# A decoder layer on eight cores: adds for a reduce, another order in the first V chunk, Q1 normalised within the last V chunk

## The diff under test

It has three parts.

1. `x_sums`: one reduce over 8 blocks of 512 becomes three additions of halves (8 to 4, 4 to 2, 2 to 1 blocks), each a signal of xsum_ok (SUMS = 3).
2. The first V chunk. PE takes `early_columns(1)` ahead of block 3 instead of block 4, sums 2 and 3 one unit later, and the first late sum after unit 15 instead of 14; one late sum instead of two lies in the V chunk, the others follow in the K chunks, a place later each. SP loads x group 1 whole, then the four ada parts. ACT makes h_hi of group 1 whole, copies units 0 to 3, and squares then. DVE takes `x_sums(2)` with the first half of `scaled_lo(3)` ahead of unit 8 instead of unit 7, the second half ahead of unit 10, and `x_sums(3)` and shift 1 ahead of unit 12. The waits for stores go from DVE and ACT in part to SP, which sends unit 4 only after 0 to 3 have landed; ACT's h_hi of group 3 waits for four stores, then for three more.
3. Q1 (units 50, 51) is normalised at units 52 and 53 of the last V chunk; shift 4 is made after the split of chunk 5, its spread stands after unit 52, shift 5 and its spread after unit 55, and `whole` of units 52 and 53 behind them. The load of chunk 4's weights no longer waits for w_lo of chunk 3.

```diff
-    ROOTS_AFTER = {5: 0, 7: 1, 9: 2, 12: 3}
+    ROOTS_AFTER = {5: 0, 7: 1, 10: 2, 13: 3}
+    SUMS = 3
...
-    LATE_AT = {TOKENS - 3: (0, 0, DB), TOKENS - 2: (1, 0, DB)}
-    LATE_AT |= {n: (2 + k // 2, k % 2 * HB, k % 2 * HB + HB) for k, n in enumerate(halves[:2 * (LATES - 2)])}
-    LATE_SUM_AFTER = {n + 1: m for n, (m, start, stop) in LATE_AT.items() if stop == DB}
+    LATE_AT = {TOKENS - 3: (0, 0, DB)}
+    LATE_AT |= {n: (1 + k // 2, k % 2 * HB, k % 2 * HB + HB) for k, n in enumerate(halves[:2 * (LATES - 1)])}
+    LATE_SUM_AFTER = {n + (2 if n < TOKENS else 1): m for n, (m, start, stop) in LATE_AT.items() if stop == DB}
...
+    def normed_at(n):
+
+        n = n if n < SECOND_Q else n - TILES if n >= SECOND_Q + TILES else -1
+        return units[n] if n >= 0 and units[n].kind != "v" else None
...
         def stored(eng, u):
 
-            eng.wait_ge(done_out[u.n % 2], 16 * (u.n // 2))
+            if u.n >= PEND + 2:
+                eng.wait_ge(done_out[u.n % 2], 16 * (u.n // 2))
...
+                    if u.n == 4:
+                        for n in range(2):
+                            sp.wait_ge(done_out[n], 16 * 2)
+                    if PEND <= u.n < PEND + 2:
+                        sp.wait_ge(done_out[u.n % 2], 16 * (u.n // 2))
...
                 for half in range(2):
                     load_x(sp, 1, half)
-                    load_ada(ADA_BUFS + 2 * half)
-                    load_ada(ADA_BUFS + 2 * half + 1)
+                for n in range(ADA_BUFS, 2 * EARLY):
+                    load_ada(n)
...
-                    pool.wait_ge(w_lo_ok, (before + 1) * DB)
-                    pool.wait_ge(shift_ok, (before + 1) * DB)
                     if chunk == W_CHUNKS - 2:
                         pool.wait_ge(acc_ok, DB * (EARLY + LATES))
-                    elif chunk == W_CHUNKS - 1:
+                    else:
+                        pool.wait_ge(w_lo_ok, (before + 1) * DB)
+                        pool.wait_ge(shift_ok, (before + 1) * DB)
+                    if chunk > W_CHUNKS - 3:
...
+                for d in range(DB):
+                    scaled_hi(1, d)
+                for u in units[:4]:
+                    held(u)
                 for half in range(2):
-                    for d in range(half * HB, (half + 1) * HB):
-                        scaled_hi(1, d)
                     x_squares(1, half)
-                for u in units[:PEND - 1]:
+                for u in units[4:PEND - 1]:
                     held(u)
...
-                for n in range(PEND - 2, PEND):
-                    act.wait_ge(done_out[n % 2], 16 * (n // 2 + 1))
                 for d in range(DB):
+                    if d in (0, 4):
+                        for n in range(2):
+                            act.wait_ge(done_out[n], 16 * (2 if d == 0 else (PEND - n + 1) // 2))
                     scaled_hi(3, d)
...
-                    nc.vector.tensor_reduce(summed(g), squares_of(g), mybir.AxisListType.X, ALU.add).then_inc(xsum_ok, 1)
-                    dve.wait_ge(xsum_ok, g + 1)
+                    low, high = x_square(g, 0), x_square(g, 1)
+                    nc.vector.tensor_tensor(low, low, high, ALU.add).then_inc(xsum_ok, 1)
+                    dve.wait_ge(xsum_ok, SUMS * g + 1)
+                    nc.vector.tensor_tensor(low[:, 0:2], low[:, 0:2], low[:, 2:4], ALU.add).then_inc(xsum_ok, 1)
+                    dve.wait_ge(xsum_ok, SUMS * g + 2)
+                    nc.vector.tensor_tensor(summed(g), low[:, 0], low[:, 1], ALU.add).then_inc(xsum_ok, 1)
+                    dve.wait_ge(xsum_ok, SUMS * (g + 1))
...
-                    if u.n == PEND:
+                    if u.n == PEND + 1:
                         x_sums(2)
+                        for d in range(HB):
+                            scaled_lo(3, d)
                         roots(2)
-                    if u.n == 2 * GN + 2:
-                        for d in range(DB):
+                    if u.n == PEND + 3:
+                        for d in range(HB, DB):
                             scaled_lo(3, d)
+                    if u.n == 3 * GN:
                         x_sums(3)
+                        for blocks in (range(HB), range(HB, DB)):
+                            shifted(1, blocks)
                         roots(GROUPS - 1)
...
-                    if u.n == FIRST_Q - 1:
+                    if u.n == LAST_V - 1:
                         shifted(W_CHUNKS - 2, range(DB))
-                    if u.n == SECOND_Q:
+                    if u.n == LAST_V + TILES - 1:
                         shifted(W_CHUNKS - 1, range(DB))
+                        for v in units[LAST_V:LAST_V + TILES]:
+                            whole(v)
...
-                    if d == HB:
+                    if d == HB - 1:
                         early_columns(1)
...
-                    if u.last and u.chunk + 2 < W_CHUNKS:
+                    if u.last and u.chunk + 3 < W_CHUNKS:
                         spread_shift(u.chunk + 1)
-                    if u.n == LAST_V + 1:
-                        spread_shift(u.chunk)
-                    if u.n == LAST_V + 2:
+                    if u.n == LAST_V:
+                        spread_shift(W_CHUNKS - 2)
+                    if u.n == LAST_V + 3:
+                        spread_shift(W_CHUNKS - 1)
+                    normed = normed_at(u.n - 1)
+                    if normed:
+                        transposes(normed)
+                    if u.n == LAST_V + 4:
                         gates_and_lambda()
```

More of the change, by code:

```diff
@@ L674, in _ @@
                 for u in units[TOKENS - 1:]:
-                    before = units[u.n - 1]
                     if u.n == TOKENS:
@@ L680, in _ @@
                             split(u.chunk + 1, d)
-                    if u.kind != "v":
-                        if u.first:
-                            shift_copy(u.chunk)
-                        squares(u)
-                    if before.kind != "v":
+                    normed, before = normed_at(u.n), normed_at(u.n - 1)
+                    if normed:
+                        if normed.first:
+                            shift_copy(normed.chunk)
+                        squares(normed)
+                    if before:
                         gained(before)
-                    if u.n == LAST_V:
+                    if u.n == LAST_V + TILES + 1:
                         shift_copy(u.chunk)
-                    if u.kind != "v":
-                        deviations(u)
-                    if u.n == LAST_V + 3:
+                    if normed:
+                        deviations(normed)
+                    if u.n == LAST_V + 5:
                         act.wait_ge(lam_mm, 1)
@@ L910, in _ @@
                             split(u.chunk + 1, d)
-                    whole(u)
-                    if u.kind == "v":
+                    if u.n < TOKENS or u.n >= LAST_V + TILES:
+                        whole(u)
                         sum_late(u, slice(0, DB))
-                    else:
+                    normed = normed_at(u.n)
+                    if normed:
+                        whole(normed)
                         sum_late(u, slice(0, 2))
-                        sums(u)
+                        sums(normed)
                         sum_late(u, slice(2, 3))
-                        root_of_sums(u)
-                        scaled(u)
+                        root_of_sums(normed)
+                        scaled(normed)
                         sum_late(u, slice(3, HB))
-                    if u.kind != "q" and follows and u.tile == length - 5:
+                    if u.kind == "k" and u.tile == length - 5:
                         shifted(u.chunk + 1, range(HB))
-                    if u.kind != "q" and follows and u.tile == length - 4:
+                    if u.kind == "k" and u.tile == length - 4:
                         shifted(u.chunk + 1, range(HB, DB))
-                    if u.n == FIRST_Q - 1:
+                    if u.n == LAST_V - 1:
                         shifted(W_CHUNKS - 2, range(DB))
-                    if u.n == SECOND_Q:
+                    if u.n == LAST_V + TILES - 1:
                         shifted(W_CHUNKS - 1, range(DB))
-                    if u.n == LAST_V + 1:
+                        for v in units[LAST_V:LAST_V + TILES]:
+                            whole(v)
+                    if u.n == LAST_V + 3:
                         rest_of_modulation()
-                    if u.n == LAST_V + 3:
+                    if u.n == LAST_V + 5:
                         lambda_all()
@@ L974, in square_sums @@
                 def square_sums(g):
-                    pe.wait_ge(xsum_ok, g + 1)
+                    pe.wait_ge(xsum_ok, SUMS * (g + 1))
                     if g:
@@ L995, in gates_and_lambda @@
                     pe.wait_ge(mod_d, 6)
+                    pe.wait_ge(qk_ok, units[LAST_V - 1].of_kind + 1)
                     nc.tensor.transpose(ps_t[0][0:6 * DB, 0:P], keep.mod[:], keep.ident[:])
```

14 lines of the change are left out of this document (4 added, 10 removed).

## The program it belongs to

```python
mod = silu(c) @ w_ada + b_ada                      # 6 parts of 1024
h = rms_norm(x, norm_mix) * (1 + scale1) + shift1
q, k, v = split(h @ w_qkv, 3)
q = rms_norm(q.reshape(.., 8, 2, 64), q_gain) * 64 ** -0.5
k = rms_norm(k.reshape(.., 8, 2, 64), k_gain)
...                                                # attention, w_o, gated residual, squared-ReLU MLP
```

## Baseline

| | us |
|---|---|
| runs | 863.28, 864.88, 927.13; median 864.88 |
| the profiled execution | 862.53 |
| its span, core 7 (slowest) | 860.8 |
| the other cores' spans | 846.9 to 854.8 |
| PE busy (matmuls), core 7 | 798.9 |
| DVE busy | 531.4 |
| ACT busy | 318.6 |

### Profiler output for the unedited kernel

The page is one execution under the profiler, slowest core; times in us unless marked ns, Lnnn a source line. Parts: engine busy times, 40 slices in busy tenths (PEclk is TensorE's granted clock), DMA queues, the critical chain, the costliest instruction groups (busy, mean ns, idle before and its releaser), DMA issues. The chain is left out here.

```text
span 860.8 us, 10478 instructions; the slowest of 8 cores (846.9 to 860.8 us)
## 1 busy us (share of the span) xinstructions
PE 798.9 (93%) x3972; PEld 645.5 (75%) x3972; DVE 531.4 (62%) x923; ACT 318.6 (37%) x501; POOL 52.9 (6%) x73
## 2 busy tenths in 40 slices
PE   4899796999999999988999978999999799999998
PEld 1778585788887888877888734656677799999997
DVE  3799675655687566877111176887858655555554
ACT  3644140322224222434100034765865544444441
POOL 0000200200002000030000000000212000000000
PEclk9878677789999999988999999999999999999999
DMA  8960815534427343171234198798645476656521
GB/s 260 305 217 30 258 60 147 184 121 135 144 88 224 108 134 98 38 219 35 64 79 167 44 278 288 226 294 293 236 164 182 132 213 196 193 187 190 184 79 50
DMA packets 89224, 140.80 MB, mean 164 GB/s; under 512 B 5588, under 2 KB 57893, under 8 KB 87077
## 3 DMA queue, kind: packets, MB, share of 16 engines
q1 hardware_dynamic: 80288, 108.03, 39.4%
q0 software_dynamic: 8640, 31.46, 11.4%
q10 hardware_dynamic: 246, 0.64, 0.2%
HBM read 121.03 MB, written 19.08 MB: 163 GB/s over the span
## 5 line engine op out<-in xcount | busy, mean ns | idle before, releaser
L1009 PE MATMUL ps_p<-w_hi,h_hi 128*128 128x512 f32 x544 | 229.3, 422 | 7.7 <-DVE w_lo L770 6.5
L1009 PE MATMUL ps_p<-w_lo,h_hi 128*128 128x512 f32 x544 | 223.3, 411 | 0.0
L1009 PE MATMUL ps_p<-w_hi,h_lo 128*128 128x512 f32 x544 | 223.3, 410 | 0.0
L1009 PEld LDWEIGHTS ps_p<-w_hi,h_hi 128*128 128x128 f32 x544 | 113.9, 209 | 29.3 <-issue 4.5
L1009 PEld LDWEIGHTS ps_p<-w_hi,h_lo 128*128 128x128 f32 x544 | 113.5, 209 | 22.3
L1009 PEld LDWEIGHTS ps_p<-w_lo,h_hi 128*128 128x128 f32 x544 | 113.9, 209 | 20.8 <-issue 0.5
L610 ACT ACTIVATE ps_p<-kn 128x512 f32<-128x512 f32 x36 | 21.7, 604 | 164.2 <-DVE kn L810 164.2
L1317 ACT ACTIVATE sc<-sc,low 128x2048 f32<-128x2048 f32 (+1 forms) x32 | 50.6, 1586 | 81.6 <-DVE low L1405 81.6
L1903 DVE TENSOR_TENSOR w_lo<-w_raw,w_hi 128x2048 fp32r<-128x2048 f32 x15 | 34.4, 2294 | 71.2 <-ACT w_hi L1871 71.2
L1941 PE MATMUL ps_h<-h_hi,w_hi 128*128 128x256 f32 x256 | 71.8, 280 | 1.8 <-PEq L1594 1.8
L1941 PE MATMUL ps_h<-h_lo,w_hi 128*128 128x256 f32 x256 | 71.7, 280 | 0.0
(11 more groups left out here) (197 smaller groups left out, 1198.2 us busy)
## 6 DMA issues: line engine op xcount, KB each, us to landing
w_raw<-in_mlp_w SPq DMA_DIRECT2D x32, 1024.0 KB, 6.7
ada_late<-in_w_ada POOLq DMA_DIRECT2D x16, 1024.0 KB, 6.5
bias<-bias_row SPq DMA_DIRECT2D x8, 2048.0 KB, 11.9
ada_early<-in_w_ada SPq DMA_DIRECT2D x8, 1024.0 KB, 13.4
k_t<-done SPq DMA_DIRECT2D x32, 256.0 KB, 2.3
k_keys<-k_t SPq DMA_DIRECT2D x32, 256.0 KB, 6.1
v_keys<-v SPq DMA_DIRECT2D x32, 256.0 KB, 7.0
v<-done SPq DMA_DIRECT2D x25, 256.0 KB, 2.4
```

The source lines that it names most:

```text
L1009: mm = nc.tensor.matmul(ps[u.n % 4][:], h[:, half, d, tokens], w[:, d], start=(d == 0 and k == 0), stop=(d == DB - 1 and k == 2))
```

## Expected

It took core 7, the slowest, to set the time, bound by about 25 us of PE waits and the clock lost behind them; 18.9 + 6.9 = 25.8 us off 863.6 gave 837.8 us, range 820 to 853.

## On the chip

Change in run time: -3.9%.

The changed kernel takes 834.8 us in the median of its four runs (827.9 to 905.8), the kernel before 864.1: 29.3 us less. The ratio is **0.961, 95% interval 0.955 to 0.967**: faster. The prediction was 837.8 us, 25.8 less. Ratios leave out the slow runs, and "undisturbed" are here the runs in which no pair of cores had a lower clock than the rest. Over all undisturbed runs of the two kernels the medians are 829.3 (six, 825.8 to 832.9) and 863.4 (21), 34 us less. Direction and range were right; by the undisturbed runs the gain was a third larger than worked out.

What follows compares the result with a forecast made beforehand.

Steps and rivals of the forecast that it cites:

- Part 1: DVE's sums of squares: adds of 2.29, 1.22 and 0.69 us make each group 3.0 us shorter, not PE time.
- the replay: First V chunk with the new order, worked through on core 7 at 0.81 of the full clock.
- Unit 4: Start of the first V chunk: x group 1 lands sooner, so unit 4 starts 4.5 us earlier.
- The two long waits: First V chunk: PE's waits of 6.1 us for sum 2 and 7.7 us for late sum 0 go.
- Unit 12, "hidden, margin 2 us": First V chunk: h of group 3, behind the stores, is ready at 108.4 us, before PE needs it at 110.6.
- The sum of part 2: First V chunk: 23.3 us gained at unit 16, less 4.4 us for K work at 0.81, net 18.9 us.
- The two stretches that the prediction left out as harmless: Two shorter stretches at 0.50: one ahead of unit 4, hidden by ACT, one following no wait; no gain counted.
- rival B: Whole kernel: no core at 0.81, core 3 decides from 854.6 us; 825 us, chance 0.12.
- Rivals A: Stores before unit 12: all three groups take 9.7 us to land, h_lo comes late; 850 us, chance 0.18.
- C: DVE's chain late at two places with 1.6 to 3 us margin; 12 us come back, 850 to 862, chance 0.12.
- Rival D: After 191 us: the 0.81 level holds through the projection, 64 us more; 900 us, chance 0.06.
- Part 3: Q chunks: 12.6 us gained, less new waits of 2.2 and 1.8 us and 1.7 us of clock; 6.9 us.

Runs made afterwards that it cites:

- experiment 4: Changed kernel with one tensor_reduce a group in place of the three adds; ratio to the kernel before 0.968, 7.5 us slower than the changed kernel.
- experiment 10: Changed kernel with the stage up to unit 4 as before; ratio to the kernel before 0.967, 6.6 us slower than the changed kernel.
- experiment 11: Changed kernel with PE asking for sum 2, sum 3 and late sum 0 one unit earlier; ratio to the kernel before 0.964, 3.7 us slower than the changed.
- experiment 3: Changed kernel without its third part (Q1 normalised where it was before); 847.2 to 864.6 us, no ratio.
- experiment 2: Kernel before with only the third part (the Q part); ratio 0.993, 6.4 us less.
- 8: Changed kernel, POOL holding w chunk 1 until stores of units 0 to 3 landed, last-stage shifts in pieces; 834.8 to 902.5 us, ratio to the kernel before 0.966, unclear.
- 9: Changed kernel, w chunk 1 held for stores 0 to 7, second half of scaled_lo(3) earlier, shifts in pieces, last spread inside unit 55; no ratio, one undisturbed run 826.4 us.
- experiment 7: Changed kernel with DVE's shifts of the last stage cut in pieces; one undisturbed run, 825.7 us.
- experiments 1: Kernel before with the three halving adds in place of the reduce, nothing else changed; ratio 0.994.

## Looking back

### Why the prediction was right, and where it was not

*Part 1.* Right: the durations to 0.02 us, and that the adds cost DVE time and not PE time by themselves. Their worth in the new order is 7.5 us (experiment 4), more than 3 us at each of two places: the two early sums hold the shifts back, which the replay didn't follow.

*Unit 4.* Right: 4.5 us earlier on core 7 was the sum, 4.7 us is measured (31.3 to 26.6 us after unit 0), 5.4 in the mean of the cores, and experiment 10 shows that it stays.

*The two long waits.* Right: both are gone, sum 2 ending at 94.8 (98.5 at 0.81) ahead of PE's 95.3. What PE's asking one unit later gave of it is 4 to 7 us (experiment 11).

*Unit 12, "hidden, margin 2 us".* Wrong for a core at full clock: 3.3 us on core 7 and 0.7 to 3.6 on the others, and on four cores a stretch of 3.4 us at 0.50 at or behind it. The landings were about as replayed (100.7 against 102.5, and 103.1 to 104.9 against 104.5). Two things failed. The replay took whole of unit 8 as long done, while it stands behind scaled_lo(3) on DVE; and it had PE at 0.81, where PE comes later and indeed doesn't wait (core 7 of experiment 3). A wait for h_lo in unit 12 was named among the things that would show the forecast wrong; the wait came there, by the next link of that chain.

*The sum of part 2 and the clock.* For a core at 0.81 the sum holds. It had 23.3 us by unit 16 and 18.9 net once 0.81 ends; core 7 of experiment 3, at 0.81 as core 7 was before, starts unit 16 23.7 us and unit 32 20.8 us earlier than that core did. What failed is the step from there to the kernel's time: the gain was read from a core that happened to be at 0.81, and the cores at full clock had more to win. On core 3 the kernel before lost 12.4 us to stretches at 0.50 before unit 16; now 6.8 us of PE work lie in them, 3.4 lost: 9.0 us back, where the sum had 5.0 less 4.4. PE's waits there fell from 25.8 to 7.2 us. 18.6 + 9.0 = 27.6, of 28.9 us measured from unit 0 to unit 16 on core 3. The two stretches that the prediction left out as harmless, and the third behind sum 3, were a good part of it.

*Which core decides.* The forecast took core 7 for what sets the time, and rival B was built on a wrong reading: that without 0.81 the kernel before would take core 3's 854.6. Its 21 undisturbed runs took 860 to 869 us as well, 863.4 in the median; 14 runs with one pair of cores at 0.936 to 0.947 took 864 to 872, 866.0 in the median, 2.6 us more. (Six further runs, with one pair at 0.928 to 0.937, took 874 to 881; when their pair was slow no trace shows.) The changed kernel with one pair at 0.950 to 0.956 took 838.2, 838.2 and 843.9 us. So the forecast of 837.8 is near the state that it was worked out for, and 8.5 us above the undisturbed one. B's time (825) came close to the undisturbed runs (825.8 to 832.9) by luck: its start was 7 us too low and its gain of 31.7 us 2.4 too small.

*Rivals A and C.* A's first landings came: the stores of units 0 to 3 took 12.2 to 12.7 us. The next ones took 2.4 to 3.2 and not 9.7, so the price was 3.3 us at unit 12 and not 10. C had two of the places with small margins fail, for 12 us; one did.

*Rival D.* No: the low level ended by itself in every profile that shows it, whatever the load: 28.1 to 190.8 and 28.4 to 191.0 us before, 28 to 188 in experiment 2, 28 to 188 and 54.5 to 214.5 in 3, 28 to 189 in 8, 54.5 to 214 in 9: each time some 160 us. The Trainium skill's rule of a limiter held while the load lasts ("TensorE: Matmul & The Clock Gate", Seeing it yourself) isn't what these traces show; its level of 13/16 is. One run of the changed kernel did take D's time, 905.8 us, with cores 4 to 7, a whole die, at 0.835 to 0.866. The kernel before has such runs too (893.5, 893.6 and 952.1 us), so they come without the change too; none was profiled, and what holds the clock down in them stays open.

*Part 3.* Right: 6.9 us was the sum, 6.4 (4 to 9) alone, 7.8 by unit 56 and 7.0 by unit 67. Both new waits came, 1.9 for 2.2 and 1.5 for 1.8 us, with one stretch at 0.50 on five of the eight cores. For the second the reason was not the one given (DVE's chain ending in shift 5) but PE's late spread: shift 5 in time left the 1.5 us as they were (experiment 7), the spread inside unit 55 took them away (9).

*Behind the projection.* Taken as unchanged, and as far as the traces tell it is. From unit 67 to the end the cores took 372.9 us in the mean before and 377.0 now. But the other twelve profiles took 373.9 to 377.4, among them experiments 1 and 2, which leave most of the old order (375.8 and 375.1), and over the undisturbed runs the mean of the cores' spans fell by 36.0 us (855.9 to 819.9), next to the 37.1 us by unit 67. So the profiled execution of the kernel before was a quick one in this stage, by some 3 us; the change gave back about 1 us or nothing.

### What to carry to other kernels

Replay a change on a core at full clock as well as on the slowest: at 0.81 PE came later and waited less, so the slowest core of one profile was neither what set the median nor what the change would free. When a wait is mended, follow every queue to the next landing that it waits for, and look at a point well behind the place: here loads issued early held one store after the other, and with them the instructions of DVE behind them. Three kernels in a row cleared the wait that they aimed at, and unit 32 started no earlier for it. The mends of the last stage, with no landing behind them, kept their 4.7 us. Small pauses of PE cost about half as much again in the clock behind them: 9.0 us for 18.6 us of waits on core 3.
